# A two-block transformer program on one core, with its beginning and its operand splits written in another order

## The chip, the cores and the metric

The program runs on one core of a Trainium2 chip. The metric is device time in microseconds (us) of one execution, from the host's launch to the end; the runs give a median and the lowest and highest of three. A profiled execution gives in addition the span, from the first to the last instruction on the core.

The core's engines run side by side, each through its own list of instructions, and meet at semaphores: PE (TensorE, matmuls), DVE (VectorE), ACT (ScalarE), POOL (GpSimd) and SP, which here only issues DMAs.

## What is computed

Two blocks, batch 1, 256 rows of width 1024, in fp32. Cut to what matters:

```python
def hybrid_mixer(hn, rope64, rope32, w_in, w_out, ...):
    proj = hn @ w_in
    (mq, mk, mv, mg, dq_, dk_, dv_, dg, sq, sk, sv, sg) = jnp.split(proj, cuts, axis=-1)
    ...
    merged = jnp.concatenate([from_heads(a_o) * jax.nn.silu(mg), from_heads(b_o) * jax.nn.silu(dg),
                              from_heads(c_o) * jax.nn.silu(sg)], axis=-1)
    return merged @ w_out

def first_block(x, mem, positions, ...):
    rope64, rope32 = rope_tables(positions, 64), rope_tables(positions, 32)
    h = x
    for l in range(2):
        h = h + hybrid_mixer(rms_norm(h, attn_norm_g[l]), rope64, rope32, ...)
        h = h + memory_cross_attention(rms_norm(h, xattn_norm_g[l]), rms_norm(mem, mem_norm_g[l]), ...)
    return rms_norm(h, final_norm_g)
```

`a_o` is a blocked causal attention (moba), `b_o` a difference of two softmaxes (diff), `c_o` a stick-breaking attention (sb). Moba and diff turn their queries and keys by angles: position times a frequency, brought into one turn, then cosine and sine. The second block puts 16 rows ahead of the 256 (272 in all) and runs a swiglu of width 2816, a mixer (sparse attention and retention), a swiglu, a swiglu, a second mixer (window attention and pooling) and a swiglu, each added to h.

## The kernel before

**Data.** Activations lie feature-major: h is 128 partitions x 8 chunks x 272 rows. All weights, 243 MB, stream from HBM once, in 472 slabs of up to 128 x 1024 fp32 (a projection tile of 128 outputs takes one, 8 chunks of 128 inputs; `sb_v` and `moba_v`, whose outputs lie rows-major, take slabs of 128 x 768). SP issues their DMAs into four buffers `w_raw`.

**Products.** Each fp32 operand is split in two: ACT copies it to a rounded `hi` (`w_hi` for a slab, L1593), and `lo` is what is left over, one subtraction (`w_lo` on DVE, L1718; for activations `xa_lo`, `xb_lo`, `ffn_lo` on POOL, L1953, or on DVE, L1721, where the step is marked urgent). A product is three matmuls into one PSUM bank: hi by hi (L1447), lo by hi (L1448), hi by lo (L1449), chunk after chunk; in the rows form these are L1467 to L1469. PE waits once per slab, for its `w_lo`.

**Order.** The program is recorded as one list of steps, and each engine walks that list and does its own part of each step. So the order in which steps are written is the order on every engine; `later` and `flush` defer a step to behind the next tiles, and `weave` runs units (generators) between the steps of a chain of tiles. `convert` records the copy of the next slab to `w_hi`, `settle` the `w_lo` that belongs to it and the DMA that refills `w_raw`; in steady state slab i+3 is converted once slab i-1 is used.

**A norm** is eight squares (ACT), seven sums (POOL, `sumsq`, L1956), one matmul against ones (L1478), then Ln and Exp on ACT to `rstd`; where rows-major outputs need it, a column is made by small matmuls (L1482). Tiles are multiplied before the norm is there, and scaled as they leave PSUM (`evict`, DVE).

**The beginning.** Eight `feed` steps multiply x by the norm's gain (DVE, into `whole`), and split the result (ACT, then POOL or DVE). Two slabs are converted behind the fourth and the eighth feed. Then come the squares, two tiles of sb, the norm, the rows of sb_v, two tiles of moba and the rows of moba_v, with the four angle tables on DVE (`angle`, 17 operations for two of them) and their sines on ACT (`rope_tables`, between two table loads) ahead of the latter. The memory rows are fed and squared beside them.

**Later.** `add_to_h` adds eight output tiles to h (DVE), feeds each to the next stage and squares it for the next norm. `pair_unit` and the cross attention mix values into a bank (`head_mix`), which ACT copies to a buffer that a `split` step then splits.

## Time and profile before

| what | value |
|---|---|
| median of 3 runs | 1647.35 us (1647.11 to 1653.21) |
| profiled execution | 1648.42 us |
| its span | 1646.6 us, so 1.8 us lie outside |
| TensorE clock granted over the span | 0.970 of 2.4 GHz |
| busy: PE, DVE, ACT, POOL | 1535.7, 991.9, 818.4, 396.3 us |

PE is busy for 93% of the span and idle for the rest, about 111 us. How this is read: a group of rows in time order gives, per instruction, its start, its length and in brackets how long its engine had stood idle before it and which instruction released it. A "wait" table sums these idle times by pair.

### The profile page before, as it was taken

Reading aid. Unit: us, or ns where it says so; the run is one execution under the profiler, and the core shown is the slowest. Engines: PE = TensorE matmul, PEld = TensorE weight load, DVE = VectorE, ACT = ScalarE, POOL = GpSimd, SP = SyncE. Lnnn points to the kernel's source line nnn. Section 1 sums busy time; section 2 is a strip of 40 time slices with the busy share of each in tenths; the row PEclk is TensorE's granted clock in tenths of the full one; section 3 lists DMA queues with packets and bytes.
Section 4 is the critical chain, followed back from the end, with each engine's and each line's share of the span. In section 5 each row is a group of like instructions: output and inputs, shape, how many; then the busy total and the mean of one; then the engine's idle time right before and its main releaser. Section 6 shows DMA issues by size and latency. Waiting matters only on the chain. (4 is left out here: it accounts for less than half of the span.)

```text
span 1646.6 us, 29353 instructions
## 1 busy us (share of the span) xinstructions
PE 1535.7 (93%) x11701; PEld 1467.5 (89%) x11701; DVE 991.9 (60%) x1779; ACT 818.4 (50%) x1488; POOL 396.3 (24%) x392
## 2 busy tenths in 40 slices
PE   5888999888989999999988899999999998899999
PEld 5777988778879999998877799999999997799999
DVE  5767646776657665547544365655556555766653
ACT  4646546556556444434544354444544445564442
POOL 2543314533313221211112142211222120142200
PEclk8999999999999999989998899999999999999999
DMA  6323635323525555543333265555555554255564
GB/s 208 115 95 99 200 102 161 128 97 109 180 78 179 171 176 168 180 134 127 103 101 107 81 191 173 175 170 177 179 172 174 174 175 139 78 180 184 188 188 132
DMA packets 73943, 244.74 MB, mean 149 GB/s; under 512 B 9168, under 2 KB 12496, under 8 KB 73808
## 3 DMA queue, kind: packets, MB, share of 16 engines
q1 hardware_dynamic: 73808, 242.87, 46.9%
q8 instruction: 93, 1.52, 0.4%
q14 instruction: 42, 0.34, 0.1%
HBM read 241.79 MB, written 1.05 MB: 147 GB/s over the span
## 5 line engine op out<-in xcount | busy, mean ns | idle before, releaser
L1447 PE MATMUL bank<-xa_hi,w_hi 128*128 128x272 f32 (+1 forms) x2136 | 628.9, 294 | 17.0 <-DVE w_lo L1718 14.3
L1718 DVE TENSOR_TENSOR w_lo<-w_raw,w_hi 128x1024 fp32r<-128x1024 f32 (+2 forms) x472 | 577.8, 1229 | 94.3 <-ACT w_hi L1593 93.8
L1449 PE MATMUL bank<-xa_hi,w_lo 128*128 128x272 f32 (+1 forms) x2136 | 618.3, 289 | 0.0
L1448 PE MATMUL bank<-xa_lo,w_hi 128*128 128x272 f32 (+1 forms) x2136 | 617.8, 289 | 0.0
L1593 ACT ACTIVATE w_hi<-w_raw 128x1024 fp32r<-128x1024 f32 (+2 forms) x472 | 470.6, 1003 | 139.8 <-PE bank L1449 118.6
L1447 PEld LDWEIGHTS bank<-xa_hi,w_hi 128*128 128x128 f32 x2136 | 409.9, 192 | 28.2 <-DVE w_lo L1718 16.2
L1448 PEld LDWEIGHTS bank<-xa_lo,w_hi 128*128 128x128 f32 x2136 | 409.4, 192 | 0.7
L1449 PEld LDWEIGHTS bank<-xa_hi,w_lo 128*128 128x128 f32 x2136 | 409.4, 192 | 0.0
L1447 PE MATMUL bank<-ffn_hi,w_hi 128*128 128x272 f32 (+1 forms) x704 | 201.7, 287 | 0.0
L1448 PE MATMUL bank<-ffn_lo,w_hi 128*128 128x272 f32 (+1 forms) x704 | 201.3, 286 | 0.0
L1449 PE MATMUL bank<-ffn_hi,w_lo 128*128 128x272 f32 (+1 forms) x704 | 200.9, 285 | 0.0
L1953 POOL TENSOR_TENSOR ffn_lo<-whole,ffn_hi 128x272 fp32r<-128x272 f32 (+1 forms) x84 | 102.7, 1223 | 396.4 <-ACT ffn_hi L1593 396.4
L1448 PEld LDWEIGHTS bank<-ffn_lo,w_hi 128*128 128x128 f32 x704 | 132.6, 188 | 0.0
L1449 PEld LDWEIGHTS bank<-ffn_hi,w_lo 128*128 128x128 f32 x704 | 132.4, 188 | 0.0
L1447 PEld LDWEIGHTS bank<-ffn_hi,w_hi 128*128 128x128 f32 x704 | 132.3, 188 | 0.0
L1593 ACT ACTIVATE ffn_hi<-whole 128x272 fp32r<-128x272 f32 (+1 forms) x88 | 37.7, 429 | 170.3 <-DVE whole L1870 170.3
L1447 PE MATMUL bank<-xb_hi,w_hi 128*128 128x256 f32 (+1 forms) x384 | 114.3, 298 | 5.2 <-DVE w_lo L1718 4.0
L1953 POOL TENSOR_TENSOR xa_lo<-whole,xa_hi 128x256 fp32r<-128x256 f32 (+1 forms) x58 | 59.1, 1019 | 232.9 <-ACT xa_hi L1593 232.8
L1448 PE MATMUL bank<-xb_lo,w_hi 128*128 128x256 f32 (+1 forms) x384 | 110.5, 288 | 0.0
L1449 PE MATMUL bank<-xb_hi,w_lo 128*128 128x256 f32 (+1 forms) x384 | 110.5, 288 | 0.0
L1751 DVE TENSOR_TENSOR whole<-bank,rstd 128x272 f32<-128x272 f32 (+1 forms) x88 | 38.4, 436 | 111.4 <-PE bank L1449 111.4
L1713 DVE SCALAR_TENSOR_TENSOR h<-bank,h 128x256 f32<-128x256 f32 (+1 forms) x80 | 34.3, 428 | 111.9 <-PE bank L1449 111.5
(314 smaller groups left out, 2030.3 us busy)
## 6 DMA issues: line engine op xcount, KB each, us to landing
w_raw<-in_ffn_in SPq DMA_DIRECT2D x176, 512.0 KB, 3.6
w_raw<-in_ffn_out SPq DMA_DIRECT2D x64, 512.0 KB, 3.5
w_raw<-in_w_in SPq DMA_DIRECT2D x48, 512.0 KB, 3.5
w_raw<-in_ev_in SPq DMA_DIRECT2D x41, 512.0 KB, 3.5
w_raw<-in_ffn_out SPq DMA_DIRECT2D x32, 384.0 KB, 4.0
w_raw<-in_w_out SPq DMA_DIRECT2D x16, 512.0 KB, 4.0
w_raw<-in_od_in SPq DMA_DIRECT2D x10, 512.0 KB, 3.8
w_raw<-in_w_xk SPq DMA_DIRECT2D x8, 512.0 KB, 3.4
```

The lines of the kernel that those rows point to most:

```text
L1447: eng.matmul(o, w_h, a_h, start=first, stop=False)
L1448: eng.matmul(o, w_h, a_l, start=False, stop=False)
L1449: return eng.matmul(o, w_l, a_h, start=False, stop=last)
L1593: return eng.activation(o, i, ACT.Copy)
L1713: return eng.scalar_tensor_tensor(out=o, in0=a, scalar=s, in1=b, op0=op0, op1=op1)
L1718: eng.tensor_tensor(st.dst, st.src, st.hi.bitcast(F32), ALU.subtract).then_inc(S["lo"], 1)
L1751: eng.tensor_tensor(st.dst, st.o, st.rs, ALU.mult).then_inc(S["evict"], 1)
L1953: eng.tensor_tensor(st.lo, st.y, st.hi.bitcast(F32), ALU.subtract).then_inc(S["split_g"], 1)
```

## The change

It writes the same computation in another order, and hands some operations to other engines:

- `mm` and `mmrows` on PE: for each slab all products with `w_hi` first, behind a wait for `w_hi`; then a wait for `w_lo` and all products with it.
- `feed`: ACT scales and rounds in one operation, DVE makes `lo` from source, gain and `hi` in one. `whole` and POOL have no part in it any more.
- The sum of a square is recorded one step later, ahead of the next square; the first norm's sums are on DVE, the others where they were.
- The beginning: conversions behind the second and the eighth feed; the first two tiles with seven chunks each, then their last chunks; the rows of sb_v straight behind them, ahead of the norm; the second pair of sb tiles next, then moba. Two of the angle tables are on DVE, two on POOL (which multiplies and adds in two operations where DVE has one). The sines come two tiles later. The memory rows come later. Positions are loaded ahead of the constants.
- `run_on` and the swiglu start with two tiles' first seven chunks and then their last ones.
- `head_mix` with an index: ACT writes `hi` and DVE `lo` straight from the bank.

```diff
 GATE_ORDER = (5, 0, 6, 1, 3, 2, 4, 7)
-FIRST_TILES = [("sb", 0), ("sb_v", 0), ("moba", 0), ("moba_v", 0), ("sb", 1), ("moba", 1), ("diff", 0), ("diff_v", 0),
+FIRST_TILES = [("sb", 0), ("sb_v", 0), ("sb", 1), ("moba", 0), ("moba_v", 0), ("moba", 1), ("diff", 0), ("diff_v", 0),
...
-                converted[i] = lo.done
+                converted[i] = hi.done, lo.done
...
+        in_hand = []
         def weight_tile(src, k, c0, n):
+            if in_hand:
+                return in_hand.pop(0)
             b, o, free = psum.take()
...
+                self.last_square = s, sq[:, 0:n], st.done, self.total[:, 0:n], self.by
+            last_square, by = None, "added"
+            def add_last(self):
+                if self.last_square:
+                    s, sq, squared, total, by = self.last_square
+                    self.added = add("sum", by=by, total=total, sq=sq, squared=squared, before=self.added, done=sig(by)).done
+                    squares.free[s] = [self.added]
+                    self.last_square = None
             def finish(self, width):
...
-        def feed(k, gain, dst, c0, n, ready, src=None, urgent=False):
-            s, y, free = whole.take()
+        def feed(k, gain, dst, c0, n, ready, src=None):
             gain = col(gain, k) if isinstance(gain, str) else gain[:, k:k + 1]
-            st = add("feed", y=y[:, 0:n], src=h[:, k, c0:c0 + n] if src is None else src, gain=gain,
-                     ready=flat(ready), free=flat(free), done=sig("fed"))
-            split(y[:, 0:n], st.done, dst, k, c0, n, s, urgent)
+            st = add("feed", src=h[:, k, c0:c0 + n] if src is None else src, gain=gain, hi=dst.hi[:, k, c0:c0 + n],
+                     lo=dst.lo[:, k, c0:c0 + n], ready=flat(ready), free=flat(dst.free), top=sig("fed_hi"), done=sig("fed"))
+            dst.ready[k] = [st.done]
         h_read = [None] * KC
...
+                if aside is not None and m == KC // 2:
+                    aside()
...
-        def head_mix(mixes, n, ready, dst):
+        def head_mix(mixes, n, ready, dst, k=None):
             b, o, free = psum.take()
-            st = add("head_mix", mixes=mixes, o=o, n=n, ready=flat(ready), free=flat(free), mixed=sig("mixed"), dst=dst,
-                     done=sig("mix_copied"))
+            st = add("head_mix", mixes=mixes, o=o, n=n, ready=flat(ready), free=flat(free), mixed=sig("mixed"), dst=dst)
+            if k is None:
+                st["parts"], st["done"] = None, sig("mix_copied")
+            else:
+                c = slice(META, META + n)
+                st["parts"], st["dfree"], st["top"] = (dst.hi[:, k, c], dst.lo[:, k, c]), flat(dst.free), sig("mix_hi")
+                st["done"] = sig("mix_lo")
+                dst.ready[k] = [st.done]
             psum.free[b] = [st.done]
             return st
-        def pair_unit(query, key, bias, bias_ready, value, ready, v_ready, dst, then, sinks=None):
+        def pair_unit(query, key, bias, bias_ready, value, ready, v_ready, dst, k, sinks=None):
...
-        def run_on(tiles, src, ahead=1):
+        def run_on(tiles, src, ahead=1, last=None):
+            if last:
+                in_hand.extend(weight_tiles(src, KC, *last, ahead, list(range(KC)), KC - 1))
             ends = [t(src) for t in tiles[:ahead]]
...
-            pos_i, pos, turns = mq[:, 0, :].bitcast(I32), mq[:, 1, :], mq[:, 2, :]
+            pos_i, pos, turns = mq[:, 0, :].bitcast(I32), mq[:, 1, :], (mq[:, 2, :], mk[:, 2, :])
+            part = mk[:, 1, :]
...
+            norm.by = "added_v"
             for k in range(KC):
-                feed(k, "attn0", xa, C0, N, x_loaded[k], urgent=(k % 2 == 0))
-                if k in (3, 7):
+                feed(k, "attn0", xa, C0, N, x_loaded[k])
+                if k in (1, 7):
                     convert()
...
+                by = ("angle_v", "angle_g")[i // 2]
+                st = add("angle", angle=(dq, dk)[i // 2][:, i % 2, :], turns=turns[i // 2], inv=const(inv), quarter=quarter, by=by,
+                         positions=positions, marks=[sig(by) for _ in range((9 if quarter else 8) + (3 if by == "angle_g" else 0))])
...
-                for _ in run_on(tiles[:2], x, 2):
-                    pass
+                in_hand.extend(weight_tiles(x, KC, C0, N, 2, list(range(KC)), KC - 1))
+                ends = [t(x) for t in tiles[:3]]
+                flush()
+                for end in ends[:2]:
+                    end()
+                    settle()
+                flush()
+                ends[2]()
+                settle()
                 if l == 0:
-                    rope_angle(0)
-                    rope_angle(1)
-                for _ in run_on(tiles[2:3], x):
-                    pass
-                if l == 0:
-                    rope_angle(2)
-                    rope_angle(3)
-                    rope_tables()
+                    for i in range(4):
+                        rope_angle(i)
                 moba = [[when(lambda t=t: len(r_mqk) >= 2 * t + 2 and r_mv, lambda t=t: moba_unit(t))] for t in range(MOBA_T)]
                 diff = [[when(lambda t=t: len(r_dqk) >= 2 * t + 2 and r_dv, diff_unit(hd)) for hd in (2 * t, 2 * t + 1)]
...
+                units = (breaking[0] + breaking[1] + moba[0] + [feed_memory(l, mem_loaded, mem_fed)] + moba[1] + diff[0] + moba[2]
...
+                if l == 0:
+                    for _ in run_on(tiles[3:5], x):
+                        pass
+                    rope_tables()
+                weave(units, chain(run_on(tiles[3 if l else 5:], x), run_on(keys, xm)), active=FIRST_ACTIVE, rate=1.1)
+                assert mem_fed
...
+                queries = run_on([plain_tile(norm, mq[:, t, :] if t < 3 else mk[:, 0, :], r_q, C0, N) for t in range(X_H)], x, 2, (C0, N))
...
-                between, ahead = list(between), []
-                for _ in range(2):
-                    ahead.append(weight_tile(x, KC, c0, n))
+                between, ahead = list(between), weight_tiles(x, KC, c0, n, 2, list(range(KC)), KC - 1)
...
                 if st.kind == "mm":
-                    w.wait_ge(st.there, *st.free)
+                    top, low = st.there
+                    w.wait_ge(top, *st.free)
                     for j, (a_hi, a_lo, ready) in enumerate(st.chunks):
                         w.wait_ge(*ready)
                         c = slice(st.cols[j] * P, (st.cols[j] + 1) * P)
-                        mm = three_products(st.o, st.wh[:, c], st.wl[:, c], a_hi, a_lo, st.first and j == 0,
-                                            st.last and j == len(st.chunks) - 1)
+                        eng.matmul(st.o, st.wh[:, c], a_hi, start=st.first and j == 0, stop=False)
+                        eng.matmul(st.o, st.wh[:, c], a_lo, start=False, stop=False)
+                    w.wait_ge(low)
+                    for j, (a_hi, _, _) in enumerate(st.chunks):
+                        c = slice(st.cols[j] * P, (st.cols[j] + 1) * P)
+                        mm = eng.matmul(st.o, st.wl[:, c], a_hi, start=False, stop=st.last and j == len(st.chunks) - 1)
                     mm.then_inc(S["slab"], 1)
...
+                elif st.kind == "feed":
+                    w.wait_ge(("cols", 16), *st.ready, *st.free)
+                    eng.activation(st.hi, st.src, ACT.Copy, scale=st.gain).then_inc(S["fed_hi"], 1)
...
+                    if st.parts:
+                        w.wait_ge(*st.dfree)
+                        copied(st.parts[0], st.o[p0:p1 + pn, 0:st.n]).then_inc(S["mix_hi"], 1)
...
+        def rope_angles(eng, w, st):
+            angle, turns, marks = st.angle, st.turns, list(st.marks)
+            name, n = marks[0]
+            w.wait_ge(SETUP, st.positions, *([(name, n - 1)] if n > 1 else []))
+            eng.tensor_scalar(angle, pos, st.inv, None, ALU.mult).then_inc(S[name], 1)
+            w.wait_ge(marks.pop(0))
+            eng.tensor_scalar(turns, angle, 1.0 / (2 * math.pi), st.quarter, ALU.mult, ALU.add).then_inc(S[name], 1)
+            w.wait_ge(marks.pop(0))
+            eng.tensor_scalar(turns, turns, MAGIC, None, ALU.add).then_inc(S[name], 1)
+            w.wait_ge(marks.pop(0))
+            eng.tensor_scalar(turns, turns, -MAGIC, None, ALU.add).then_inc(S[name], 1)
+            for c in (C1, C2, C3):
+                w.wait_ge(marks.pop(0))
+                if st.by == "angle_v":
+                    eng.scalar_tensor_tensor(out=angle, in0=turns, scalar=-c, in1=angle, op0=ALU.mult, op1=ALU.add).then_inc(S[name], 1)
+                    continue
+                eng.tensor_scalar(part, turns, -c, None, ALU.mult).then_inc(S[name], 1)
+                w.wait_ge(marks.pop(0))
+                eng.tensor_tensor(angle, angle, part, ALU.add).then_inc(S[name], 1)
+            if st.quarter:
+                w.wait_ge(marks.pop(0))
+                eng.tensor_scalar(angle, angle, math.pi / 2, None, ALU.add).then_inc(S[name], 1)
+            w.wait_ge(marks.pop(0))
+            eng.tensor_scalar(angle, angle, -3.1415925, 3.1415925, ALU.max, ALU.min).then_inc(S[name], 1)
...
                 elif st.kind == "feed":
-                    w.wait_ge(("cols", 16), *st.ready, *st.free)
-                    scaled(st.y, st.src, st.gain, ALU.mult).then_inc(S["fed"], 1)
+                    w.wait_ge(("cols", 16), st.top)
+                    fused(st.lo, st.src, st.gain, st.hi.bitcast(F32), ALU.mult, ALU.subtract).then_inc(S["fed"], 1)
...
+                elif st.kind == "head_mix" and st.parts:
+                    hi, lo = st.parts
+                    w.wait_ge(st.top)
+                    eng.tensor_tensor(lo, st.o[:, 0:st.n], hi.bitcast(F32), ALU.subtract).then_inc(S["mix_lo"], 1)
...
+                if st.kind == "angle" and st.by == "angle_g":
+                    rope_angles(eng, w, st)
```


PE at the start of the program: the end of the second tile and what stands behind it. `xa` is the fed input, `bank` a PSUM bank. Before:

```order
L1447 MATMUL bank<-xa_hi,w_hi 128x256
L1448 MATMUL bank<-xa_lo,w_hi 128x256
L1449 MATMUL bank<-xa_hi,w_lo 128x256
L1447 MATMUL bank<-xa_hi,w_hi 128x256
L1448 MATMUL bank<-xa_lo,w_hi 128x256
L1449 MATMUL bank<-xa_hi,w_lo 128x256
L1478 MATMUL bank<-sumsq,consts 128x256
L1467 MATMUL bank<-w_hi,xa_hi 128x384
L1468 MATMUL bank<-w_hi,xa_lo 128x384
```

Now:

```order
L1479 MATMUL bank<-xa_hi,w_hi 128x256
L1480 MATMUL bank<-xa_lo,w_hi 128x256
L1484 MATMUL bank<-xa_hi,w_lo 128x256 x7
L1479 MATMUL bank<-xa_hi,w_hi 128x256
L1480 MATMUL bank<-xa_lo,w_hi 128x256
L1484 MATMUL bank<-xa_hi,w_lo 128x256
L1479 MATMUL bank<-xa_hi,w_hi 128x256
L1480 MATMUL bank<-xa_lo,w_hi 128x256
L1484 MATMUL bank<-xa_hi,w_lo 128x256
L1493 MATMUL bank<-w_hi,xa_hi 128x384
L1494 MATMUL bank<-w_hi,xa_lo 128x384
```

The eighth chunks stand by themselves behind both tiles' first seven, the products with `w_lo` stand in one run, and the rows of sb_v (128x384) follow at once, where the matmul of the norm (L1478, now L1507) stood between; that one now stands behind all rows of sb_v, with the column's right behind it.

ACT from its first feed on, up to the norm. Before:

```order
L1593 ACTIVATE xa_hi<-whole 128x256 x4
L1593 ACTIVATE w_hi<-w_raw 128x1024
L1593 ACTIVATE xa_hi<-whole 128x256 x4
L1593 ACTIVATE w_hi<-w_raw 128x1024
L1606 ACTIVATE sumsq<-h 128x256
L1606 ACTIVATE square<-h 128x256 x7
L1593 ACTIVATE w_hi<-w_raw 128x768 x3
L1609 ACTIVATE rstd<-bank,consts 128x256
L1611 ACTIVATE rstd<-rstd 128x256
L1593 ACTIVATE w_hi<-w_raw 128x768
L1593 ACTIVATE w_hi<-w_raw 128x1024 x2
```

Now:

```order
L1635 ACTIVATE xa_hi<-h,cols 128x256 x2
L1622 ACTIVATE w_hi<-w_raw 128x1024
L1635 ACTIVATE xa_hi<-h,cols 128x256 x6
L1622 ACTIVATE w_hi<-w_raw 128x1024
L1638 ACTIVATE sumsq<-h 128x256
L1638 ACTIVATE square<-h 128x256 x7
L1622 ACTIVATE w_hi<-w_raw 128x768 x4
L1622 ACTIVATE w_hi<-w_raw 128x1024 x3
L1641 ACTIVATE rstd<-bank,consts 128x256
L1643 ACTIVATE rstd<-rstd 128x256
L1676 ACTIVATE sb_v<-bank,rstd_col 128x384 x2
L1622 ACTIVATE w_hi<-w_raw 128x1024
```

The first slab's copy moved from behind four feeds to behind two, and more slabs are copied ahead of the norm.

ACT around the sines (L1631, now L1663). `stick` are the steps of the stick-breaking attention. Before:

```order
L1593 ACTIVATE w_hi<-w_raw 128x768
L1644 ACTIVATE sb_v<-bank,rstd_col 128x384 x2
L1631 ACT_TABLE_LOAD
L1631 ACTIVATE rope_cos<-diff_q 128x256
L1631 ACTIVATE rope_sin<-diff_q 128x256
L1631 ACTIVATE rope_cos<-diff_k 128x256
L1631 ACTIVATE rope_sin<-diff_k 128x256
L1600 ACT_TABLE_LOAD
L1593 ACTIVATE mem_hi<-whole 128x256
L1606 ACTIVATE sumsq<-gate 128x256
L1593 ACTIVATE mem_hi<-whole 128x256
```

Now:

```order
L1622 ACTIVATE w_hi<-w_raw 128x768
L1663 ACT_TABLE_LOAD
L1663 ACTIVATE rope_cos<-diff_q 128x256
L1663 ACTIVATE rope_sin<-diff_q 128x256
L1663 ACTIVATE rope_cos<-diff_k 128x256
L1663 ACTIVATE rope_sin<-diff_k 128x256
L1629 ACT_TABLE_LOAD
L1708 ACTIVATE stick<-bank 128x384 x2
L1711 ACTIVATE stick<-stick 128x384 x2
L1714 ACTIVATE stick<-stick 128x384 x2
L1622 ACTIVATE w_hi<-w_raw 128x768
```

The memory rows no longer stand behind the sines; the steps of `stick` do, and the next slab's copy behind them.

POOL from its first operation on, where before it had `xa_lo` x4, `sumsq` x7 and the memory's `mem_lo`. Now:

```order
L1745 TENSOR_SCALAR diff_k<-moba_q,consts 128x256
L1747 TENSOR_SCALAR moba_k<-diff_k 128x256
L1749 TENSOR_SCALAR moba_k<-moba_k 128x256
L1751 TENSOR_SCALAR moba_k<-moba_k 128x256
L1757 TENSOR_SCALAR moba_k<-moba_k 128x256
L1759 TENSOR_TENSOR diff_k<-diff_k,moba_k 128x256
L1757 TENSOR_SCALAR moba_k<-moba_k 128x256
L1759 TENSOR_TENSOR diff_k<-diff_k,moba_k 128x256
L1757 TENSOR_SCALAR moba_k<-moba_k 128x256
L1759 TENSOR_TENSOR diff_k<-diff_k,moba_k 128x256
L1762 TENSOR_SCALAR diff_k<-diff_k 128x256
L1764 TENSOR_SCALAR diff_k<-diff_k 128x256
```

These twelve make the third angle table; eleven more make the fourth, and the first operation on `stick` comes behind them.

## Rows read from the trace of the kernel before

**Rows 1.** The page's first line, and busy time of each engine.
```profile
span 1646.6 us, 29353 instructions
PE 1535.7 (93%) x11701; PEld 1467.5 (89%) x11701; DVE 991.9 (60%) x1779; ACT 818.4 (50%) x1488; POOL 396.3 (24%) x392
```

**Rows 2.** Windows: stretch, length, busy us (instructions) by engine, clock granted, DMA share, GB/s.
```profile
20.00:40.00 20.00, 14.61 (x64) 13.58 (x63) 14.61 (x31) 8.15 (x13) 3.36 (x4) 0.80 0.43 134
600.00:700.00 100.00, 100.00 (x799) 100.00 (x798) 56.87 (x71) 45.36 (x63) 18.46 (x19) 1.00 0.58 175
```

**Rows 3.** Waits of PE: its line and releaser, total us, times, longest us.
```profile
PE bank L1447 <- DVE w_lo L1718: 23.5, 10, 11.6
PE bank L1467 <- DVE w_lo L1718: 10.8, 5, 5.5
PE bank L1498 <- POOL moba_k L1961: 8.4, 6, 2.9
```

**Rows 4.** PE in order of time: start us, us, operation, idle before and releaser.
```profile
11.57 0.58 PE L1447 MATMUL bank<-xa_hi,w_hi 128*128 128x256 f32 x1 [11.57 <-DVE w_lo L1718]
...
23.84 0.70 PE L1478 MATMUL bank<-sumsq,consts 128*128 128x256 f32 x2 [3.30 <-POOL sumsq L1956]
...
34.49 0.45 PE L1467 MATMUL bank<-w_hi,xa_hi 128*128 128x384 f32 x1 [2.10 <-DVE w_lo L1718]
...
38.86 0.58 PE L1447 MATMUL bank<-xa_hi,w_hi 128*128 128x256 f32 x1
...
51.68 0.45 PE L1467 MATMUL bank<-w_hi,xa_hi 128*128 128x384 f32 x1 [1.53 <-DVE w_lo L1718]
...
59.57 0.69 PE L1467 MATMUL bank<-w_hi,xa_hi 128*128 128x384 f32 x1 [5.51 <-DVE w_lo L1718]
```

**Rows 5.** DMA issues between 1.6 and 2.1 us: KB, us to landing.
```profile
w_raw<-in_w_in SPq DMA_DIRECT2D x1, 512.0 KB, 6.4
```

**Rows 6.** ACT in order of time, the opening.
```profile
9.22 1.04 ACT L1593 ACTIVATE w_hi<-w_raw 128x1024 fp32r<-128x1024 f32 x1
...
46.46 0.42 ACT L1631 ACTIVATE rope_sin<-diff_k 128x256 f32<-128x256 f32 x1 [2.66 <-DVE diff_k L1710]
46.90 1.28 ACT L1600 ACT_TABLE_LOAD   x1
...
55.56 0.83 ACT L1593 ACTIVATE w_hi<-w_raw 128x768 fp32r<-128x768 f32 x1
```

**Rows 7.** DVE in order of time, the opening.
```profile
10.29 1.23 DVE L1718 TENSOR_TENSOR w_lo<-w_raw,w_hi 128x1024 fp32r<-128x1024 f32 x1 [1.43 <-ACT w_hi L1593]
...
27.51 0.29 DVE L1710 TENSOR_SCALAR moba_q<-diff_q 128x256 f32<-128x256 f32 x1
...
28.50 1.34 DVE L1713 SCALAR_TENSOR_TENSOR diff_q<-moba_q,diff_q 128x256 f32<-128x256 f32 x3
```

**Rows 8.** POOL in order of time, three places.
```profile
13.48 0.73 POOL L1953 TENSOR_TENSOR xa_lo<-whole,xa_hi 128x256 fp32r<-128x256 f32 x1 [3.36 <-ACT xa_hi L1593]
...
16.85 6.94 POOL L1956 TENSOR_TENSOR sumsq<-sumsq,square 128x256 f32<-128x256 f32 x7 [0.82 <-ACT square L1606]
...
92.81 1.52 POOL L1961 TENSOR_TENSOR moba_k<-moba_k,turn_qk 128x256 f32<-128x256 f32 x1
...
258.65 1.18 POOL L1956 TENSOR_TENSOR sumsq<-sumsq,square 128x256 f32<-128x256 f32 x1
```

**Rows 9.** DVE in order of time, w_xo of layer 0.
```profile
254.44 0.68 DVE L1718 TENSOR_TENSOR w_lo<-w_raw,w_hi 128x512 fp32r<-128x512 f32 x1
...
257.98 1.26 DVE L1718 TENSOR_TENSOR w_lo<-w_raw,w_hi 128x512 fp32r<-128x512 f32 x1 [0.56 <-ACT w_hi L1593]
```

**Rows 10.** PE in order of time, behind the opening.
```profile
180.12 0.39 PE L1447 MATMUL bank<-mem_hi,w_hi 128*128 128x256 f32 x1 [0.96 <-DVE w_lo L1718]
...
259.29 0.39 PE L1447 MATMUL bank<-xa_hi,w_hi 128*128 128x256 f32 x1 [1.97 <-DVE w_lo L1718]
...
494.29 0.58 PE L1447 MATMUL bank<-xb_hi,w_hi 128*128 128x256 f32 x1 [3.96 <-DVE w_lo L1718]
```

119 lines of the change are left out of this document (45 added, 74 removed).

## Prediction

> **What bounds the kernel now.** I read the page first. PE is busy for 1535.7 of 1646.6 us [rows 1], and the change leaves the number and the shapes of the large matmuls as they are. So what it can win is PE's idle time, 110.9 us, and what a lower clock costs. The windows come next: in the middle of the second block PE does 799 matmuls in 100 us without a pause, 125 ns each at the full clock (2.4 GHz), while from 20 to 40 us it is busy for 14.6 of 20 us at 0.80 of that clock [rows 2]. The idle time thus lies at the beginning and at the stages of attention, not in the swiglus. The table of PE's waits says for what: 34.3 us for `w_lo` in 15 waits, 8.4 us for a turned key [rows 3]. The rows in time order place the large ones: 11.57 us before the first matmul, 3.30 for the norm's sum, 2.10, 1.53 and 5.51 for `w_lo` within the first 60 us [rows 4]; and later, one row each, for the memory's keys, both ends of the cross attention [rows 10].
>
> **The sum** is made against the profiled execution's own 1648.4 us (span 1646.6, and 1.8 outside), which is 1.1 above the median of the runs; I take that 1.1 off at the end.
>
> **The start: the first matmul.** Slab 0's DMA is issued at 1.6 to 2.1 us and lands 6.4 later, at 8.0 to 8.5 [rows 5]. ACT copied it from 9.22 on, for 1.04, and DVE's `w_lo` behind it took 1.23 [rows 6, 7]; PE began at 11.57 [rows 4]. Now ACT has two feeds ahead of the copy instead of four and PE needs the copy alone: 8.1 + 1.04, so 9.2, at most 10.3 if the copy begins where it does now. The last chunk of the input, which came late, now stands behind both tiles' first seven.
>
> **The start: up to the second pair of tiles.** From its first matmul to the tile behind the column PE took 38.86 - 11.57 = 27.3 us [rows 4]. Of this 3.30 and 2.10 are waits that go: the rows of sb_v, which need no norm, stand ahead of it and are converted earlier. The clock gives back some: 14.6 busy us at 0.80 are 11.7 at the full clock, 2.9 [rows 2]. That leaves 19.0. A wait is new: the norm's matmul and the column's are now neighbours, and between them ACT does Ln and Exp. The trace has no such wait; the nearest row is ACT's sine of the same size, 0.42 [rows 6], two of these with two handovers being 1.2 as an estimate; not under 0.8, and not over 3.3, the present wait for the sum. So 9.2 + 19.0 + 1.2 = 29.4 against 38.86: **-9.5**.
>
> **The start: sines, and what stands behind them.** Behind this point PE waits today 1.53 and 5.51, 7.0 us [rows 4], because ACT's sines wait for the last angle (46.46, idle for 2.66) and DVE's and ACT's stick steps and the memory's rows stand before the next slab [rows 6]. Now two angle tables are on DVE, behind the column: 17 operations of 0.29 to 0.45 [rows 7], about 6.4 us, so done near 36. The other two are 23 operations on POOL, which before ran no operation of that form. Below, DVE's 0.29 each [rows 7]; above, 1.18, POOL's two-input operation beside DVE work; between, 0.73 where it ran alone and 6.94/7 = 0.99 for the sums at this very time [rows 8]. Begun near 18 (where the sums began, at 16.85), they end at 25, 35, 41 or 45. I take 0.99, the nearest in time and company: 41. Then ACT does four sines, two table loads (1.28), six passes of stick (as the sine, 0.42) and a slab's copy, 0.83 [rows 6]: 1.7 + 2.6 + 2.5 + 0.8 = 7.6, so that slab is there near 48.4. PE meanwhile has four tiles of 24 matmuls of 256 columns (125 x 256/272 = 118 ns: 2.8 each) and 12 of 384 (2.1) from 29.4 on: it runs dry at 42.8. A stall of 5.6 takes the place of 7.0; at the lowest price the bound is DVE's 36 and the stall 0.8, at the highest 9.8. So **-1.4** (-6.2 to +2.8), and the start as a whole **-10.9**, between -16 and -6.
>
> The Trainium skill bears on that price: the GPSIMD Engine Reference, section 3.1, has an operation of one input at about one element a cycle and one of two inputs at some 2.6; no run here shows the first. By it the angles would be an estimate of 0.3 to 0.4 us each, done before DVE's, and the start would gain 16 instead of 10.9.
>
> **The turned key.** POOL turns moba's keys in two operations; the second took 1.52 where the same size alone takes 0.73 [rows 8], and PE waited for it six times, 8.4 in all, at most 2.9 [rows 3]. Each feed took one POOL subtraction, and the memory's stood right between the turns; with `feed` on ACT and DVE none is left there, only the sums. I take 1.8 off the two long waits: **-3.6**; the bounds are 0 (POOL late through ACT's sines instead) and -8.4.
>
> **Two waits instead of one.** A product with `w_hi` can start one `w_lo` earlier, 0.68 to 1.26 us [rows 7, 9]. Where slabs are ahead (the swiglus, all of rows 2's second window) that is hidden behind the matmuls of the slab before, and worth nothing. It shows where PE waits for `w_lo`: the memory's keys (0.96, three to a layer, six in all), 1.97 at w_xo, 3.96 at the last tiles of layer 1 [rows 10]. The keys are paced by a loop through the gates on POOL, DVE and ACT that stands between them, so a wait moved there comes back in part: of 5.8 I take **-2.6** (0 to -5.8). For the other two I take one `w_lo` of 1.2 each, less 0.2: **-2.2** (0 to -5.9).
>
> **Feed and direct splits.** In `add_to_h` a chunk cost DVE two operations, the sum into h and the scaling (0.45, a third of 1.34, is the nearest row for the one, 0.29 for the other [rows 7]), ACT a copy (0.42, as the sine [rows 6]) and POOL 0.73 or more [rows 8]; now ACT works from h, and DVE's `lo` (0.45) waits for it. Behind that wait on DVE stands the next `w_lo`, for which PE waits where slabs are short, so what the missing POOL step gives the last chunk is paid back there; in the long stages both are hidden by eight times 24 matmuls or more per stage. Together 0, between -4 and +4. Mixes split straight from the bank save one pass each at the ends of the mixers: **-1** (0 to -3). The memory's rows, later now, hide behind the gates; positions land earlier by one transfer, worth nothing since consts is needed too; the 16 added rows, fed in the middle of layer 1's last stage instead of ahead of it, are small beside it.
>
> **A rule that speaks against it.** A `w_lo` of 512 columns takes 0.68, and 1.26 where POOL works beside it [rows 9]; POOL's operation there takes 1.18 instead of 0.73 [rows 8]. The Trainium skill, SBUF — State Buffer, section "SBUF: two separate sides", says why: a DVE operation with two inputs in SBUF and a POOL operation that reads SBUF share a port pair, and the later one waits for the whole of the earlier. The trace agrees. By it the angles on POOL would not only be slow but would make DVE's `w_lo` of the start late; that is the second rival.
>
> **Sum:** -10.9 - 3.6 - 2.6 - 2.2 - 1 = -20.3, so 1628.1 for a profiled execution and **1627** for the median. Its own range, with the stall and the smaller terms half way to their bounds, is 1620 to 1634; I give it 0.50.
>
> **Rivals.** (1) All of the waits go that could: the start -16, the turned keys -8.4, the w_lo waits -11.7, -36 in all: 1611 to 1619. For it speaks that a one-input operation on POOL may be near DVE's 0.29; against it the loop through the gates. 0.13. (2) POOL's angles at 1.18, and eight `w_lo` between 18 and 42 late by 0.58 each, 4.6, past the 1.9 of `w_hi` matmuls that cover one: start -6 and +4.6, the rest -9.4: -11, with half of the rest -6: 1634 to 1641. Rows 8 and 9 speak for it, and the cover against it. 0.20. (3) No change: PE comes to the gates 11 us earlier, but ACT's, DVE's and POOL's chains of attention, begun only behind the sines (46.9 today, about 45 here), end when they did, and PE waits there. Then -2 to -7: 1640 to 1646. POOL is without feeds then, which speaks against it. 0.11. (4) Slower: the new order of products costs PE its rate, everywhere. To turn -20 into +8, 28 us over 11701 matmuls, takes 2.4 ns each, 2% of 125 ns. Both orders load a new stationary operand for each matmul, and PEld is as busy as PE at the full rate [rows 2], so nothing hides a longer load; but neither order asks for more loads. 1656 and above. 0.06.
>
> Half a percent, 8.2 us, is about what a measurement of this kernel can tell from no change. Below 1639.1 lie the forecast, (1), most of (2) and a little of (3): 0.81. Within half a percent the rest of (2) and (3): 0.13. Slower 0.06. Leaving out the slower one and the far ends, 8 in 10 is 1612 to 1641.
>
> **What would show it.** The first matmul near 9.2; no wait at the norm's sum over 1.5; the first matmul of the second sb pair near 29; POOL's TENSOR_SCALAR near 1.0, with the last sine near 43; one stall of PE of about 5 between 42 and 50; waits for `w_lo` at L1467's successor gone; the turned keys' waits near 5 in all; windows from 600 to 700 us with 799 matmuls. I am wrong if PE's stall behind the sines is above 10, if the idle time moves to the gates, or if a full window holds fewer than 785 matmuls.

## The result, and the profile after

| | runs | median us | lowest to highest | profiled execution | its span | granted clock |
|---|---|---|---|---|---|---|
| before | 20 | 1653.19 | 1641.37 to 1657.09 | 1648.42 | 1646.6 | 0.970 |
| changed | 20 | 1642.26 | 1631.63 to 1650.10 | 1631.63 | 1629.8 | 0.975 |

The ratio is 0.9943, interval 0.9924 to 0.9963: 0.6% faster, 9.4 us, where 20 were forecast. The median is 1.3 us above the upper end of the 8-in-10 range, 1641. The 20 runs of before lie 5.8 us above the three on which the forecast stood, which explains little of the miss (1653.2 less 20.3 is 1632.9), and the profiled execution of the changed kernel is the fastest of its 20. So the two profiles, 16.8 us apart, must not be read as the effect.

The page of the changed kernel, span and engines (before: [rows 1]):

```profile
span 1629.8 us, 29183 instructions
PE 1524.7 (94%) x11701; PEld 1459.3 (90%) x11701; DVE 1010.8 (62%) x1766; ACT 819.1 (50%) x1472; POOL 313.4 (19%) x315
```

The matmuls are the same 11701. PE's idle time is 105.1 us, by 5.8 less than before; POOL is 83 us freer and DVE 19 busier. PE's waits (its line and releaser, total us, times, longest; before: [rows 3]):

```profile
PE bank L1479 <- ACT w_hi L1622: 17.0, 8, 9.1
...
PE bank L1527 <- POOL moba_k L2011: 7.7, 6, 2.6
...
PE bank L1516 <- DVE raw_qk L1813: 4.4, 1, 4.4
...
PE bank L1544 <- DVE sb_k L1813: 4.1, 2, 2.7
```

The waits for `w_lo`, 34.3 us in [rows 3], are nearly gone; half as much came back as waits for `w_hi`, 9.1 of it the first matmul's. The turned keys wait almost as long as before. Two waits are new, for `raw_qk` and `sb_k`. PE in order of time (start, us, operation, idle before and releaser; before: [rows 4, 10]):

```profile
9.13 0.58 PE L1479 MATMUL bank<-xa_hi,w_hi 128*128 128x256 f32 x1 [9.13 <-ACT w_hi L1622]
...
26.84 0.70 PE L1507 MATMUL bank<-sumsq,consts 128*128 128x256 f32 x2 [1.09 <-DVE sumsq L1786]
28.55 0.60 PE L1511 MATMUL bank<-consts,rstd 1*128 1x1 f32 x4 [1.01 <-ACT rstd L1643]
...
41.66 0.70 PE L1544 MATMUL bank<-sb_q,sb_k 64*128 64x256 f32 x4 [2.75 <-DVE sb_k L1813]
...
50.04 0.70 PE L1516 MATMUL bank<-raw_qk,consts 128*128 128x256 f32 x2 [4.42 <-DVE raw_qk L1813]
...
83.18 0.93 PE L1527 MATMUL bank<-moba_k,moba_q 64*128 64x128 f32 x8 [2.61 <-POOL moba_k L2011]
...
270.08 0.60 PE L1511 MATMUL bank<-consts,rstd 1*128 1x1 f32 x4 [1.01 <-ACT rstd L1643]
272.05 0.70 PE L1544 MATMUL bank<-sb_q,sb_k 64*128 64x256 f32 x4 [1.37 <-DVE sb_k L1813]
...
303.13 1.48 PE L1527 MATMUL bank<-moba_k,moba_q 64*128 64x128 f32 x8 [2.28 <-POOL moba_k L2011]
...
489.75 0.40 PE L1479 MATMUL bank<-xa_hi,w_hi 128*128 128x272 f32 x1 [2.57 <-DVE xa_lo L1775]
```

The opening is as forecast: first matmul at 9.13, the norm's and the column's waits 1.09 and 1.01, and the tile behind them at 29.08. Then PE runs dry twice, 2.75 and 4.42. The rows at 270 and 272 stand at the start of layer 1, the one at 303 is its second turned key, the last one stands at the end of its cross attention; neither the start nor the end had a term with this sign. What lies behind the dry places, on POOL, ACT and DVE (same columns):

```profile
19.30 0.93 POOL L1745 TENSOR_SCALAR diff_k<-moba_q,consts 128x256 f32<-128x256 f32 x1 [18.88 <-DVE moba_q L1846]
20.31 0.40 POOL L1747 TENSOR_SCALAR moba_k<-diff_k 128x256 f32<-128x256 f32 x1
...
38.83 0.78 POOL L1759 TENSOR_TENSOR diff_k<-diff_k,moba_k 128x256 f32<-128x256 f32 x1
...
41.89 1.66 POOL L1764 TENSOR_SCALAR diff_k<-diff_k 128x256 f32<-128x256 f32 x1
```

```profile
39.79 0.42 ACT L1663 ACTIVATE rope_sin<-diff_q 128x256 f32<-128x256 f32 x1 [4.13 <-DVE diff_q L1764]
...
43.59 0.42 ACT L1663 ACTIVATE rope_sin<-diff_k 128x256 f32<-128x256 f32 x1 [3.07 <-POOL diff_k L1764]
...
47.72 0.84 ACT L1622 ACTIVATE w_hi<-w_raw 128x768 fp32r<-128x768 f32 x1
```

```profile
39.06 0.70 DVE L1764 TENSOR_SCALAR diff_q<-diff_q 128x256 f32<-128x256 f32 x1
```

POOL's 23 operations run from 19.30 to 43.55, 1.06 us from one to the next; the last sine begins at 43.59 and the slab behind it is copied at 48.56. DVE's 17 run from 30.98 to 39.76, and only behind them does DVE copy `sb_k` out of its bank (41.15), for which PE waits 2.75.

To see where the 11 us of the medians lie, I cut PE's time into stages, each from the start of its first matmul (less the wait ahead of it) to that of the next; in brackets PE's idle time in it. "Filled" are the experiments e10 and e8 below, in which useless matmuls stand in the waits and the clock is nearly full in both kernels. A stage's time also follows the clock of that one execution: the even mixer, which is the same code in all filled versions of the changed kernel, takes 213.6 to 218.3 in their profiles.

| stage, us (idle) | before | changed | changed again (e1) | before, filled | changed, filled |
|---|---|---|---|---|---|
| opening, to the tile behind the column | 38.86 (18.0) | 29.08 (11.7) | 29.42 (12.0) | 37.53 | 30.01 |
| rest of the attention of layer 0 | 133.36 (20.1) | 132.96 (19.1) | 139.07 (21.1) | 135.08 | 131.32 |
| the memory's keys, two layers | 29.66 (5.2) | 27.31 (3.3) | 26.43 (2.6) | 29.69 | 27.45 |
| w_xo of layer 0 | 15.90 (2.2) | 16.25 (2.6) | 16.22 | 15.74 | 15.83 |
| attention of layer 1 | 141.23 (13.9) | 142.60 (15.8) | 143.29 (16.4) | 139.78 | 142.27 |
| w_xo of layer 1, both norms | 28.01 (6.2) | 30.15 (7.4) | 30.18 (7.6) | 28.01 | 30.16 |
| first swiglu, its first half | 127.48 | 126.75 | 126.75 | 127.48 | 126.76 |
| even mixer | 226.92 (24.3) | 224.55 (25.7) | 228.67 (23.0) | 214.87 | 217.42 |

### The profile page after: what moved, and what is told of

Same layout as the page of the kernel before. It is cut to its first block and busy times, and to the rows that moved or that the text cites. A ratio compares the mean times of both kernels' runs of the same rounds, so it can differ in the third digit from the quotient of the medians.

```text
span 1629.8 us, 29183 instructions
## 1 busy us (share of the span) xinstructions
PE 1524.7 (94%) x11701; PEld 1459.3 (90%) x11701; DVE 1010.8 (62%) x1766; ACT 819.1 (50%) x1472; POOL 313.4 (19%) x315
## 3 DMA queue, kind: packets, MB, share of 16 engines
q8 instruction: 93, 1.52, 0.4%
## 5 line engine op out<-in xcount | busy, mean ns | idle before, releaser
L1479 PE MATMUL bank<-xa_hi,w_hi 128*128 128x272 f32 (+1 forms) x2136 | 558.5, 294 | 14.7 <-ACT w_hi L1622 11.7
L1480 PE MATMUL bank<-xa_lo,w_hi 128*128 128x272 f32 (+1 forms) x2136 | 548.7, 289 | 0.0
L1484 PE MATMUL bank<-xa_hi,w_lo 128*128 128x272 f32 (+1 forms) x2136 | 311.6, 286 | 1.0 <-DVE w_lo L1780 1.0
L1484 PEld LDWEIGHTS bank<-xa_hi,w_lo 128*128 128x128 f32 x2136 | 283.5, 189 | 1.2 <-DVE w_lo L1780 1.2
L1480 PE MATMUL bank<-ffn_lo,w_hi 128*128 128x272 f32 (+1 forms) x704 | 177.6, 286 | 0.0
L1479 PE MATMUL bank<-ffn_hi,w_hi 128*128 128x272 f32 (+1 forms) x704 | 177.5, 286 | 0.0
L2006 POOL TENSOR_TENSOR sumsq<-sumsq,square 128x256 f32<-128x256 f32 (+1 forms) x70 | 53.9, 770 | 414.9 <-ACT square L1638 414.6
L1484 PE MATMUL bank<-ffn_hi,w_lo 128*128 128x272 f32 (+1 forms) x704 | 102.4, 286 | 0.0
L1484 PEld LDWEIGHTS bank<-ffn_hi,w_lo 128*128 128x128 f32 x704 | 93.1, 188 | 0.0
L1813 DVE TENSOR_TENSOR ffn_gated<-bank,rstd 128x272 f32<-128x272 f32 (+1 forms) x88 | 38.4, 436 | 73.8 <-PE bank L1484 66.5
```

The lines of the kernel that those rows point to most:

```text
L1479: eng.matmul(st.o, st.wh[:, c], a_hi, start=st.first and j == 0, stop=False)
L1480: eng.matmul(st.o, st.wh[:, c], a_lo, start=False, stop=False)
L1484: mm = eng.matmul(st.o, st.wl[:, c], a_hi, start=False, stop=st.last and j == len(st.chunks) - 1)
L1813: eng.tensor_tensor(st.dst, st.o, st.rs, ALU.mult).then_inc(S["evict"], 1)
L2006: eng.tensor_tensor(st.total, st.total, st.sq, ALU.add).then_inc(S["added"], 1)
```

## The experiments

Diffs are against the changed kernel where nothing else is said. "Before" in a ratio is always the kernel before on the same chip. The runs come from four chips, on which that kernel has medians of 1650.6 to 1653.4, so medians of different experiments can be off by 2 to 3 us against one another.

**e1: the changed kernel once more**, without an edit, because its profile was its fastest run.

> The changed kernel once more, unaltered. Theory A (the profile shown, 1629.8 us at a granted clock of 0.975, was lucky in its clock; the program's own work and waits are the same every time): PE's idle time comes out at 103 +- 2 us again, the spans of the timed runs lie between 1630 and 1650 and follow the clock, 1.2 to 1.6 us for each 0.001 of it, and against the kernel before the median is 9 to 11 us lower. Rival B (the long runs wait longer somewhere): the idle time grows with the span, by 10 us or more in a span of 1642, at a clock near 0.975.

Median 1638.45 (6 runs), ratio 0.9931 [0.9903, 0.9958]; profile 1639.86, clock 0.968, and PE is idle for 104.3 us of its span against 105.1. So the waits are no longer in all, and the 8.2 us between the two profiles are the clock. The same stretch, 5 us from the wait of the second turned key on, which waits 2.61 and 2.58, and the whole even mixer (windows, columns as in [rows 2]); first the changed kernel, then e1:

```profile
83.00:88.00 5.00, 4.82 (x40) 4.47 (x41) 3.63 (x14) 2.42 (x9) 2.37 (x4) 1.00 0.37 107
...
689.79:914.34 224.55, 198.90 (x1413) 178.12 (x1411) 119.02 (x272) 101.24 (x213) 33.29 (x37) 0.91 0.34 109
```

```profile
84.15:89.15 5.00, 4.82 (x28) 4.52 (x29) 3.23 (x12) 2.42 (x9) 2.38 (x4) 0.66 0.32 107
...
694.59:923.26 228.67, 205.72 (x1412) 184.29 (x1411) 119.12 (x272) 101.28 (x213) 33.29 (x37) 0.88 0.33 107
```

Behind the same wait PE had the full clock in one execution and fell to 1.2 GHz for a part of the stretch in the other: 28 matmuls instead of 40, with the same busy time. The mixer's matmuls keep PE busy 6.8 us longer at 0.88 than at 0.91. Over all runs shown with their clock, a thousandth of the mean clock goes with 1.4 us in the changed kernel (26 runs) and 1.0 in before (74 runs). At equal clock, 0.967 to 0.968, the means are 1639.3 (5 runs) and 1652.1 (32).

**e3 and e9: one part of the change on the kernel before.** e3 has the new order of products and its two waits, e9 the new feed:

```diff
-                converted[i] = lo.done
+                converted[i] = hi.done, lo.done
...
+                    top, low = st.there
+                    w.wait_ge(top, *st.free)
...
+                    w.wait_ge(low)
```

```diff
-            s, y, free = whole.take()
-            st = add("feed", y=y[:, 0:n], ...
-            split(y[:, 0:n], st.done, dst, k, c0, n, s, urgent)
+            st = add("feed", src=..., gain=gain, hi=dst.hi[:, k, c0:c0 + n], lo=dst.lo[:, k, c0:c0 + n], ...
```

> The kernel before with nothing changed but the order of products and the two waits per slab. Theory A: first matmul 1.2 us earlier, the waits for w_lo at 34, 52 and 60 us each shorter by one w_lo (1.0 to 1.5), the keys' by 0.8 in all per layer, the late 3.96 and 1.97 by 1 each: PE idle 8 to 12 us less than 108, time -6 to -10 us against the kernel before; this edit alone would then bring most of the whole gain, and the rest of the change little. Rival C (the waits only change their name, since ACT's copy comes as late): less than 3 us.

> The kernel before with nothing changed but feed: ACT scales and rounds, DVE makes lo in one operation. Undone in the changed kernel it took the whole gain with it. Theory A (it is worth that only together with the new order: there POOL's subtractions stand ahead of the second turned key, a wait of 6.8 instead of 2.6, and the last chunks come 4 us late; in the order of before the same subtractions stood beside shorter waits): the opening 1 to 2 us shorter, the turned keys' waits 8.4 to about 5, the layer ends 1 to 2 longer; time -2 to -5. Rival B (the feed is the gain, wherever it stands): time -8 to -12. Rival C (nothing): within 2.

e3: 1650.76 (12 runs), ratio 0.9989 [0.9974, 1.0004], no gain. Opening, keys and w_xo of layer 0 give 2.0, 2.4 and 1.9, each of the first three swiglus 0.6 to 0.8, but the last tiles take 3.2 more, the attention of layer 1 takes 3.1 more with 3.3 us more idle time, and that of layer 0 takes 2.3 more although it has 3.3 us less idle: there the clock was 0.92 instead of 0.97. e9: 1657.64 (12), ratio 1.0035 [1.002, 1.005]: slower by 5.8, which no theory had. Why, shows DVE at w_xo of layer 0 (same columns as above, here e9):

```profile
257.59 0.41 DVE L1716 SCALAR_TENSOR_TENSOR h<-bank,h 128x256 f32<-128x256 f32 x1
258.57 0.48 DVE L1716 SCALAR_TENSOR_TENSOR xb_lo<-h,cols,xb_hi 128x256 fp32r<-128x256 f32 x1 [0.58 <-ACT xb_hi L1606]
258.98 1.24 DVE L1721 TENSOR_TENSOR w_lo<-w_raw,w_hi 128x512 fp32r<-128x512 f32 x1
```

For each chunk DVE stands 0.58 us for ACT's `xb_hi`, and the next `w_lo`, which needs nothing from it, stands behind. PE's wait there is 3.64 instead of 1.97 [rows 10].

**e2, e4, e5, e6, e7: one part undone or moved.** (The comments in the diff only name the run.) Old order of products (e2, also in e15); all four angles on DVE (e4); old feed (e5, also in e12); the start of layer 1 as before (e6, also in e16); the sines behind the first stick unit (e7, also in e11):

```diff
-                    w.wait_ge(top, *st.free)
+                    w.wait_ge(top, low, *st.free)            # e2, and three products per chunk
...
-                by = ("angle_v", "angle_g")[i // 2]
+                by = "angle_v"                               # e4
...
-            st = add("feed", src=..., hi=..., lo=..., top=sig("fed_hi"), done=sig("fed"))
+            st = add("feed_whole", y=y[:, 0:n], ...)         # e5
+            split(y[:, 0:n], st.done, dst, k, c0, n, s, urgent)
...
+                else:                                        # e6, layer 1
+                    for _ in run_on(tiles[:2], x, 2):
+                        pass
+                    for _ in run_on(tiles[2:3], x):
+                        pass
...
-                    rope_tables()
+                    units.insert(1, sines())                 # e7
```

> The changed kernel with the old order of products: one wait per slab, for w_hi and w_lo, and hi-hi, lo-hi, hi-lo chunk after chunk. Theory A (products first with w_hi save one w_lo only where PE really waits for a slab: first matmul 1.2, keys 1 and 1 to 2, the last tiles of the first block): first matmul 1.2 us later, PE idle +4 to +8 us, the swiglus' 1008 matmuls unchanged at 126.7 +- 0.3 us, time +4 to +8 us against the changed kernel. Rival B (the order also sets PE's pace: 126.75 us in the changed kernel, 127.48 before): the swiglus go back to 127.5, some 3 us more over four of them, time +7 to +11. Rival C (the waits only change their name): idle and time within 2 us.

> The changed kernel with all four angle tables on DVE. In the changed kernel POOL made its two in 24.3 us, 1.06 us an operation, and ended at 43.5; DVE ended its own at 39.7, behind the column at 30.8. Theory A (the last angle holds ACT's sines, and these the stick steps and the slab for which PE waits 4.4 us): DVE needs some 7 us more, without POOL beside it each operation is 0.1 to 0.15 us shorter, so the last angle ends near 44 and the evictions of sb_q and sb_k behind it come 5 us later: stall of PE +1 to +5 us, time +1 to +5. Rival B (POOL's angles were free): no difference within 1 us in the stall. Rival C (POOL and DVE held each other up): DVE alone is done before 42, and the stall is 1 to 2 us shorter.

> The changed kernel with feed as before: DVE scales into whole, ACT copies, POOL subtracts (DVE where it was marked urgent). Theory A (the new feed, in which DVE's lo waits for ACT and stands ahead of w_lo and the next sum into h, made the ends of the cross attention and the joint stage slower: waits for xb_lo 1.9 at the start of layer 1, xa_lo 2.6 and w_hi 1 to 2 in the joint stage): the start of layer 1 back to 1.1 and w_xo 1 with joint from 30.2 to about 28 us, idle there 7.5 to 6.2; in the first weave POOL again has 16 subtractions, and the waits for the turned keys go from 7.7 to 8.4; the opening loses 1 to 2 us. In all within 3 us of the changed kernel. Rival B (the feed is what gained): 4 to 10 us slower, with more idle time in the weaves.

> The changed kernel with the start of layer 1 in the order of before: two tiles, norm, rows, column, instead of two tiles to the seventh chunk, rows, norm and column side by side. Theory A (the new order, made for the beginning, costs layer 1 two waits, 1.0 to 1.5 between norm and column and 1.4 for sb_k behind it, since nothing is late there that it could help): these two go, the weave of layer 1 is 2 to 3 us shorter in idle time (15.7 to about 13), time -1 to -3. Rival B (what is saved comes back at the first turned key, 2.3 now): idle in that weave within 1 us.

> The changed kernel with the four sines (and their two table loads) behind the first stick unit and one more tile. Theory A (ACT waits 4.1 and 3.1 us in the sines for DVE's and POOL's angles, and the stick steps, DVE's eviction of raw_qk behind them and the next slab wait for that: PE's stall of 4.4 to 6.2 at the first turn): the stick steps of ACT move ahead into the time in which the sines wait, the stall shrinks by 3 to 5 us, time -2 to -5. Rival B (DVE, which ends its angles at 39.7 and then has two evictions and two w_lo, holds the stick steps just as well): the stall moves by less than 1.5 us, and the turned keys, now waiting for later sines, take it back.

| | median us (runs) | ratio to before | clock of its profile |
|---|---|---|---|
| changed (e1) | 1638.45 (6) | 0.9931 [0.9903, 0.9958] | 0.968 |
| e2 old products | 1644.41 (9) | 0.9959 [0.9942, 0.9975] | 0.970 |
| e4 angles on DVE | 1637.63 (6) | 0.992 [0.99, 0.994] | 0.968 |
| e5 old feed | 1652.00 (12) | 1.0001 [0.9986, 1.0016] | 0.964 |
| e6 layer 1's start | 1640.50 (6) | 0.9935 [0.9912, 0.9959] | 0.967 |
| e7 sines later | 1630.64 (6) | 0.9864 [0.9841, 0.9887] | 0.971 |

e2 gives back some 4.6 of the gain by its ratio. e4 is a miss: with no angle on POOL, one stall of 6.44 at `sb_k` stands where the changed kernel has 2.75 + 4.42 and e1 1.80 + 6.17; POOL's angles neither win nor cost. e5 gives the whole gain back. Its opening is 33.60 instead of 29.08, and POOL in front of the second turned key shows the largest single wait of the rest (first POOL, then PE, both e5):

```profile
88.22 1.71 POOL L2006 TENSOR_TENSOR mem_lo<-whole,mem_hi 128x256 fp32r<-128x256 f32 x1
89.89 0.77 POOL L2009 TENSOR_TENSOR sumsq<-sumsq,square 128x256 f32<-128x256 f32 x1
90.62 0.77 POOL L2012 TENSOR_TENSOR moba_k<-raw_qk,rope_cos 128x256 f32<-128x256 f32 x1
91.53 0.72 POOL L2014 TENSOR_TENSOR moba_k<-moba_k,turn_qk 128x256 f32<-128x256 f32 x1
```

```profile
92.36 1.23 PE L1527 MATMUL bank<-moba_k,moba_q 64*128 64x128 f32 x6 [6.84 <-POOL moba_k L2014]
```

The memory's subtraction, moved to this place by the change, would have stood on POOL right there; the new feed takes it off. e6 wins nothing although its start is the old one. e7 is the fastest of these; its stage of layer 0 has 14.5 idle instead of 19.1 and its mean clock over the runs is 0.9725.

**e8 and e10: matmuls into the waits.** In front of 25 waits PE gets 86 useless matmuls in all (172 records), into a bank that the next step overwrites; e10 puts 102 into 24 waits of the kernel before, those in an open bank adding zeros. They add work and change nothing of the order.

```diff
+            FILL = {("mm", 1): 10, ("column", 1): 1, ("stick", 2): 3, ("rotate", 1): 8, ("head_scores", 1): 1, ...
+                    for _ in range(n):
+                        eng.matmul(o[:, 0:256], a, b, start=True, stop=True)
```

> The changed kernel with 86 more matmuls of 128 x 256 on constants, whose results are overwritten, in 25 of PE's waits (10 ahead of the first matmul, 1 to 8 in the others, about two thirds of each wait). Theory A (run by run the time differs with the stretches at 1.2 GHz that follow waits of 1 to 4 us; PE kept busy in these waits does not fall to it): granted clock 0.975 or more, 0.98 likely, less scatter of the spans than 1630 to 1650, median 4 to 15 us below the changed kernel, although the fillings themselves may delay PE by up to 5 us. Rival B (the clock falls without regard to these waits, by time or by what the weaves do): clock 0.963 to 0.972 as before, time the same or up to 5 us longer.

> The kernel before with its own waits filled: some 110 more matmuls whose results are overwritten or are zero, in 25 waits, as in the changed kernel with filled waits (1616.4 us at a clock of 0.985 to 0.992). Theory A (what the change is worth does not hang on the clock; 5 us of idle time, 3 of pace, 3 of the rows of sb_v at half clock): clock 0.983 or more, time 1624 to 1630, so 8 to 14 more than the changed kernel filled, with a scatter of 3 us at most. Rival B (the change's gain was larger than measured and a worse clock took it back): 1633 to 1640, 17 to 23 more. Rival C (the gain was itself a matter of clock): below 1621.

e8: 1616.39 (1615.01 to 1618.07), ratio 0.9788 [0.9765, 0.981]. e10: 1628.86 (1627.55 to 1630.36), ratio 0.9857 [0.9836, 0.9877]. More work makes either kernel faster by over 20 us. These runs, four of each, agree within 3 us, where the 20 runs of the result spread over 16 to 18. The page of e8, whose clock is 0.989, and its even mixer (with 60 records of added matmuls in it):

```profile
PE 1546.4 (96%) x11873; PEld 1476.0 (91%) x11873; DVE 1007.8 (62%) x1766; ACT 818.7 (51%) x1472; POOL 315.6 (20%) x316
```

```profile
687.07:904.49 217.42, 204.17 (x1472) 183.03 (x1471) 119.06 (x272) 100.76 (x213) 33.31 (x37) 0.96 0.34 113
```

Where e1 had 1412 matmuls in 228.67 us at 0.88, e8 does 1472 in 217.42 at 0.96. Between the two filled kernels the change is worth 12.5 us by their medians and 11.4 by their ratios, with the clock nearly out of play.

**e11, e12, e15, e16: the undone parts again, on the filled kernel**, whose runs scatter less: 3 to 8 us over the four or five runs of each version. e11 has 79 useless matmuls, e12 90, the others 86.

> The changed kernel with the sines behind the first stick unit and the waits filled as far as they are left. Theory A (the two add up in idle time, 3 to 4 us of the first weave, and the rest of what the later sines gave, 5 to 6 of their 9 us, was clock, which the fillings give already): 1611 to 1614. Rival B (both gains add up whole): 1606 to 1608. Rival C (the fillings had used that stall up): within 1.5 us of 1616.4.

> The changed kernel with the old feed and with filled waits, beside the changed kernel with filled waits (1616.4). Theory A (the feed is worth 7 to 10 us by its waits: 4 in the opening, 4 at the second turned key, 2 in the joint stage, 2 back at the first w_xo): 1623 to 1627. Rival B (the feed's waits cost little and the clock behind them much): 1617 to 1620.

> The changed kernel with filled waits and the old order of products. Theory A (the order is worth 2.9 us of pace in the four swiglus, 0.6 or so in the rest, and one w_lo at the first matmul, at the keys and at both w_xo): 1616.4 + 6 to 10, the swiglus at 127.4 and 66.1. Rival B (the w_lo waits only change their name, and pace is all): +3 to +4.

> The changed kernel with filled waits and the start of layer 1 in the order of before. Theory A (that order costs 2 us there: 1.0 between norm and column, 1.4 for sb_k): weave of layer 1 140 to 141 instead of 142.3, time -1 to -2.5. Rival B (it comes back at later waits, as in the unfilled run, whose idle time in that weave was no less): within 1 us.

Against e8's 1616.39: old feed 1625.68, +9.3 (8.1 by the ratios); old products 1620.71, +4.3 (3.5, and the two intervals overlap); the start of layer 1 as before 1617.46 and the sines later 1616.90, nothing. The feed and the products are worth somewhat less than e5 and e2 said. What e7 won, it did not win here.

**e13 and e14: two suspected places, on the filled kernel.** e13 lets DVE do `w_lo` ahead of the chunk's `lo`; e14 puts the memory's rows behind more units.

```diff
+                settle()
                 if feeds is not None:
                     feed(m, feeds[0], feeds[1], norm.c0, norm.n, h_ready[m])
-                settle()
...
-                units = (breaking[0] + breaking[1] + moba[0] + [feed_memory(l, mem_loaded, mem_fed)] + moba[1] + diff[0] + moba[2]
+                units = (breaking[0] + breaking[1] + moba[0] + moba[1] + diff[0] + [feed_memory(l, mem_loaded, mem_fed)] + moba[2]
```

> The changed kernel with filled waits, and in add_to_h the next slab's w_lo ahead of feed. Theory A (DVE stands idle for 0.58 in each tile, between its sum into h and the lo that waits for ACT's hi, with the next w_lo behind it: 3.4 us a tile in the joint stage, against 2.8 before): the w_lo fills that time, the joint stage goes from 30.2 to 26 to 28 us and w_xo 0 from 15.8 to 14 to 15, time -2 to -5 against 1616.4. Rival B (the loop there is set by ACT, which has hi, two squares and w_hi in it): within 1 us.

> The changed kernel with filled waits, and the memory's rows fed four units later. Theory A (the second turned key of layer 0 came no earlier because the memory's rows now stand beside it: their lo on DVE ahead of the turn, their sums on POOL between its two operations, which takes 1.65 instead of 0.73): the wait there, 0.7 behind its filling (2.6 without), goes and the first weave is 1 to 3 us shorter, unless the same rows stand in the way at the diff keys, 1.6 and more there. Rival B (the key is late by DVE's w_lo and PE's own turn): no change of more than 1 us at that key.

e13: 1610.86 (5 runs), ratio 0.975 [0.9728, 0.9772], 5.5 better than e8; w_xo of layer 0 takes 13.01 instead of 15.83, that of layer 1 26.88 instead of 30.16. One chunk on DVE in layer 1, from `h` to `h`, first in the changed kernel (3.41), then in e13 (3.09):

```profile
488.22 0.41 DVE L1775 SCALAR_TENSOR_TENSOR h<-bank,h 128x256 f32<-128x256 f32 x1
489.21 0.48 DVE L1775 SCALAR_TENSOR_TENSOR xa_lo<-h,joint_gain,xa_hi 128x256 fp32r<-128x256 f32 x1 [0.57 <-ACT xa_hi L1635]
489.61 1.76 DVE L1780 TENSOR_TENSOR w_lo<-w_raw,w_hi 128x1024 fp32r<-128x1024 f32 x1
...
491.63 0.41 DVE L1775 SCALAR_TENSOR_TENSOR h<-bank,h 128x256 f32<-128x256 f32 x1
```

```profile
479.60 0.42 DVE L1804 SCALAR_TENSOR_TENSOR h<-bank,h 128x256 f32<-128x256 f32 x1
480.33 1.23 DVE L1809 TENSOR_TENSOR w_lo<-w_raw,w_hi 128x1024 fp32r<-128x1024 f32 x1 [0.31 <-ACT w_hi L1651]
481.47 0.96 DVE L1804 SCALAR_TENSOR_TENSOR xa_lo<-h,joint_gain,xa_hi 128x256 fp32r<-128x256 f32 x1
...
482.69 0.41 DVE L1804 SCALAR_TENSOR_TENSOR h<-bank,h 128x256 f32<-128x256 f32 x1
```

e14: 1624.66 (5), ratio 0.9834 [0.9808, 0.9859], 8.3 worse than e8 where its theory had it 1 to 3 better. The second turned key waits no more, and the waits stand further on, at `diff` and the third key (2.57 instead of 0.56): the memory's rows have to go somewhere between the gates. One of them in PE's order of time, after a second key without a wait, and POOL's turn of that key:

```profile
82.75 0.93 PE L1556 MATMUL bank<-moba_k,moba_q 64*128 64x128 f32 x8
95.47 1.06 PE L1556 MATMUL bank<-diff_k,diff_q 32*128 32x128 f32 x16 [1.62 <-POOL diff_k L2042]
```

```profile
80.63 0.73 POOL L2042 TENSOR_TENSOR moba_k<-moba_k,turn_qk 128x256 f32<-128x256 f32 x1 [2.47 <-DVE turn_qk L1854]
```

**e17 and e18: e7's and e13's moves together**, without and with the added matmuls.

> The changed kernel with two steps moved and nothing added: the sines behind the first stick unit, w_lo ahead of feed in add_to_h. Theory A (idle time: 4 us of the first weave, 2.8 at w_xo 0, 3.3 in the joint stage; the clock takes its usual share): joint stage 27, w_xo 0 13, time 1624 to 1628, some 24 to 28 below the kernel before, so what the forecast had and more. Rival B (the two moves meet: with other starting times the layers' later waits take back 3 us or more): 1629 or more.

> The same two moves with PE's waits filled. Theory A (the later sines were worth nothing on top of the fillings, w_lo ahead 5.5): 1609 to 1612, no better than w_lo ahead alone, and 14 to 17 below e17, which is the clock's part of e17. Rival B (with w_lo ahead the later sines count again): 1605 to 1608.

e17: 1630.28 (1618.15 to 1632.99, 6 runs), ratio 0.9865 [0.9838, 0.9891], the same as e7 alone within its scatter, though w_xo of layer 0 is 13.02 there too. e18: 1610.32 (1604.92 to 1611.98), ratio 0.9747 [0.9727, 0.9767], as e13. So the best times are 1.4% below before with nothing added (e7, e17) and 2.5% with added matmuls (e13, e18).

## Why the forecast held or failed

**Right: the opening.** 9.13 for 9.2, 29.08 for 29.4, the column's wait 1.01 for 1.2: -9.8 for -9.5. The wait for the norm's sum stayed under 1.5. **Half right: the sines.** POOL's angles cost 1.06 each for 0.99 and end at 43.5, not 41, and the slab is there at 48.6 for 48.4. But DVE's own angles took 8.8 us for the 6.4 of the sum, and the forecast's one stall for a slab came as two waits that ended with DVE, 2.75 for `sb_k` behind those angles and 4.42 for `raw_qk` behind the steps of `stick`: 7.2 in all for 5.6 (e1: 8.0). Instead of -1.4 this is 0 to +1. The second rival, too, had its condition in part: a `w_lo` beside the angles takes 1.72 (1.23 in [rows 7]):

```profile
28.87 1.72 DVE L1780 TENSOR_TENSOR w_lo<-w_raw,w_hi 128x1024 fp32r<-128x1024 f32 x1
```

The Trainium skill's rule of the shared port pair (SBUF — State Buffer, section "SBUF: two separate sides") agrees with this row. The Trainium skill's figure for POOL with one input (GPSIMD Engine Reference, section 3.1), an estimate of 0.3 to 0.4 us here, does not agree with most rows: L1747 took 0.40 and 0.46, the others with one input 0.85 to 1.71, and those with two inputs between them 0.72 to 1.28; the measurement decides.

**Right: two waits instead of one at the memory's keys**, -2.35 in two layers for -2.6.

**Failed: the turned keys**, -0.7 for -3.6. The step had the memory's subtraction on POOL "right between the turns" and took 1.8 off each of the two long waits, since "none is left there, only the sums". That holds for no long wait of the kernel before. These are 2.89 in layer 0 and 2.83 in layer 1; in layer 0 the last memory row on POOL is over 20 us earlier (in layer 1 as well, 303 against 324), and the turn of 1.52 [rows 8] runs beside a `w_lo` (POOL, DVE, PE, all before):

```profile
71.74 0.73 POOL L1956 TENSOR_TENSOR sumsq<-sumsq,square 128x256 f32<-128x256 f32 x1
...
92.25 1.50 DVE L1718 TENSOR_TENSOR w_lo<-w_raw,w_hi 128x1024 fp32r<-128x1024 f32 x1
...
94.43 0.93 PE L1498 MATMUL bank<-moba_k,moba_q 64*128 64x128 f32 x8 [2.89 <-POOL moba_k L1961]
```

So there was no feed to take away. In the changed kernel the turn is as long in both layers, 1.65 and 1.64, and in layer 1 the wait is 2.28 with no memory row near. In layer 0 the memory's rows, which the prediction had "hide behind the gates", now stand just here. POOL and DVE in the 6 us ahead of the wait of 2.61:

```profile
77.82 2.60 POOL L2006 TENSOR_TENSOR sumsq<-sumsq,square 128x256 f32<-128x256 f32 x2
80.37 0.91 POOL L2009 TENSOR_TENSOR moba_k<-raw_qk,rope_cos 128x256 f32<-128x256 f32 x1
81.42 1.65 POOL L2011 TENSOR_TENSOR moba_k<-moba_k,turn_qk 128x256 f32<-128x256 f32 x1
```

```profile
78.86 1.84 DVE L1775 SCALAR_TENSOR_TENSOR mem_lo<-gate,cols,mem_hi 128x256 fp32r<-128x256 f32 x2
80.62 0.41 DVE L1825 TENSOR_TENSOR turn_qk<-bank,rope_sin 128x256 f32<-128x256 f32 x1
```

The memory's sums (2.60 for two) hold POOL up to the first turn, and its `mem_lo`, now on DVE, the `turn_qk` for which the second turn waits. In e14, without them and with the turn begun ahead of the `w_lo` (80.63 and 80.80), it takes 0.73 and PE's wait is gone. e5 shows the other half: with the old feed at this place the wait is 6.84. So the "Together 0" of "Feed and direct splits" hid a dependence between two parts. The feed alone costs 5.8 us on before (e9), and in the new order it is worth 8 to 9 (e12). By e12's stages against e8's, the old feed takes 4.8 more in the opening, 7.4 in layer 0's attention (the memory's new place is in it, and its clock is 0.96 instead of 0.99), 5.4 in layer 1's and 2.1 at the last tiles, and 2.5 less at w_xo of layer 0, 2.3 less at the memory's keys and 3.7 less in the even mixer, which is its noise.

**Failed: w_xo and the last tiles**, +0.1 and +2.15 (filled) for -2.2 in all. The prediction saw that the next `w_lo` stands behind DVE's wait for ACT and set it off against POOL's missing step ("paid back there"); but PE waits for DVE there, and 0.58 in every chunk is paid on the path. e9 shows the loss alone, 2.3 and 2.5 us, e13 its removal, 2.8 and 3.3. At the last tiles the order of products has a part in it too: alone it costs 3.2 there (e3).

**Left out: the start of layer 1.** The new order makes waits of 1.01 and 1.37 there, and that stage is 1.4 longer (2.5 filled). Undoing it wins nothing (e6, e16: the stage is then 143.6 in the filled kernel), so the order of the tiles is not the whole cause. The traces show a further part: the stage's first matmul on `xb` waits 1.93 for the last `xb_lo`, 1.1 before. With the old order of products (e15) that wait is gone and the stage is 139.4, but w_xo of layer 0, ahead of it, takes 17.8 instead of 15.8. So part of what the new order wins at w_xo comes back behind its border; the rest stays open. **Left out, on the good side:** PE's pace in the swiglus. 96 matmuls of 272 columns take 12.05 us with the products in the new order, 12.11 in the old (starts of the matmuls; e3 12.05 too): 0.4%, 0.6 us of the 127.48 of the first half. In the last swiglu, with 256 columns, its first half shows none of it: 96 take 11.36 in either order (and its second half is 0.3 longer in the new one), so this is no general gain. The fourth rival had this place, with the other sign and five times the size. The mixes, -1 forecast, can't be read: the even mixer's noise in filled profiles is nearly 5 us.

**Sum.** Filled, by the forecast's steps: opening and layer 0's attention -11.3 (forecast -10.9, and half of the keys, -1.8), keys -2.2, w_xo and the last tiles +2.2, layer 1's attention +2.5, even mixer +2.6 (within its noise), odd mixer -0.5; the rest, about -6.5, is the queries' tiles (-3.3) and the swiglus (-1.8) above all, of which the forecast had nothing. These two profiles lie 13.2 apart, the medians 12.5. Of 20 us, 11.4 to 12.5 are there when the clock is nearly held, and 9.4 to 11.4 when it is not, so most of the miss is not clock. The forecast took the clock's return, 2.9 us from [rows 2], as a settled gain. In the opening it came; elsewhere the clock behind each remaining wait differs from run to run, and single runs of the changed kernel lie up to 10.6 us below their median and 7.8 above.

**Not settled.** Why PE falls to 1.2 GHz behind a wait of 2.6 us in one execution and not in the next. And what e7 wins: its stage has 4.6 us less idle, and its clock is 5 thousandths higher, 5 to 8 us by the slopes of e1; filled, its layer 0 is 2.1 shorter and layer 1 and its queries 2.9 longer, and nothing remains.

## What to carry to other kernels

Price the parts of a change together where they use one engine at one place: the feed alone lost 5.8 us, and in the new order it is worth 8 to 9, in part because another part had moved work onto the engine that it frees. Before taking a wait off, find the row that makes it: the turned keys' waits had no feed near them. When work is split between two engines, look at what stands behind the one that waits: putting `w_lo` ahead of a `lo` that waits for ACT won 5.5 us where the clock was held (e13), with one line moved; unfilled, beside the later sines, it won nothing that the scatter lets one see (e17). And when a kernel has short waits all along, compare many runs with their clocks, or hold the clock, before reading a few microseconds out of two profiles.

## What the runs showed of the hardware

Useless matmuls in the waits raise the mean granted clock from 0.967 to 0.988 and take 22 to 26 us off a kernel of 1650, before and after the change alike, although PE does 1.5% more matmuls. The four runs of each (e8, e10) lie within 3 us of one another, those of the other filled versions within 3 to 8, where without them 20 runs spread over 16 to 18. On POOL most operations on 128x256 with one input took 0.85 to 1.71 us in the chain of angles, no less than the two-input ones among them (0.72 to 1.28; 0.73 alone in [rows 8]); L1747, with one input too, took 0.40 and 0.46. The order in which the three products go to PE changes its pace by 0.4% at 272 columns and not at all in the first half of the swiglu with 256, with the same number of stationary loads. POOL's turn of a key, 0.73 where it begins ahead of a `w_lo` on DVE (e14), took 1.52 to 1.65 where it runs beside one begun ahead of it.
